# Taking the PSUM banks of the products in turn from six instead of four

## What was changed

The products, the transposes and the scores take their banks in turn from banks 0 to 5 instead of 0 to 3.

```diff
         result, normed = [HA, HW], [HNA, HNB]
 
-        banks, beats = Banks(4), Beats()
+        banks, beats = Banks(6), Beats()
         freed_by = {}
```

## What the kernel has to compute

```python
for l in range(DEPTH):                       # first block, DEPTH = 2
    xn = _rmsnorm(h, pre_norm_g[l])
    proj = xn @ w_in[l] + b_in[l]
    c_h, c_b, c_c, c_z, r_q, r_k, r_v, r_z, g_a, g_b = jnp.split(proj, split_at, axis=-1)
    y_a = _short_conv_branch(c_h, c_b, c_c, c_z, conv_w[l], conv_b[l], w_conv_out[l])
    y_b = _retention_branch(r_q, r_k, r_v, r_z, ret_gn_g[l], w_ret_out[l])
    y = jax.nn.sigmoid(g_a) * y_a + jax.nn.sigmoid(g_b) * y_b
    y = y @ w_o[l]
    h = h + _rmsnorm(y, post_norm_g[l])
...
proj = xn @ w_in[layer]                      # second block, one layer
hq, hf, hi, hgate, gq, gk, gv, glow, ggate = jnp.split(proj, offsets, axis=-1)
...
h = h + (mixed @ w_out[layer]).astype(h.dtype)
hn = rms_norm(h, norm2_g[layer])
h = h + peer_ffn(hn, peer_w_q[layer], peer_sub_keys[layer], peer_u[layer], peer_v[layer]).astype(h.dtype)
...
act = jax.nn.gelu(jnp.einsum('td,thkd->thk', xb, u[expert]), approximate=False)   # in peer_ffn
return jnp.einsum('thk,thkd->td', (g * act).astype(xb.dtype), v[expert])
```

## The kernel as it stood

| what | value |
|---|---|
| time, median of 3 runs | 3504.57 us (3500.77 to 3505.66) |
| the profiled execution's own time | 3497.2 us |
| its span | 3495.9 us |
| TensorE busy (matmul) | 2960.7 us, 85% |
| weight loader busy | 2378.7 us, 68% |
| VectorE busy | 2324.4 us, 66% |
| ScalarE busy | 1245.1 us, 36% |
| GpSimd busy | 1247.2 us, 36% |
| mean granted TensorE clock | 0.952 |

### Profiler output for the unedited kernel

How to read it: one execution, slowest core, us unless ns; L and a number is a source line. 1 busy time by engine, 2 the same in 40 slices (tenths; PEclk the granted TensorE clock), 3 DMA queues, 4 the chain that set the end, 5 groups by cost and what they waited for, 6 DMA issues and landing times.

```text
span 3495.9 us, 46691 instructions
## 1 busy us (share of the span) xinstructions
PE 2960.7 (85%) x18456; PEld 2378.7 (68%) x18456; DVE 2324.4 (66%) x4081; ACT 1245.1 (36%) x1952; POOL 1247.2 (36%) x1028
## 2 busy tenths in 40 slices
PE   7999889999888868998889999988877667777777
PEld 7999789989877858877778877777766222222222
DVE  5555556545557699878778877876968984444442
ACT  4434444443442434433344434344233111111111
POOL 0000000000000001566535565643426777777775
PEclk9999999999999989999989999999988899999999
DMA  5545345644543426999889988887868889999998
GB/s 182 177 156 161 119 159 163 190 153 159 164 157 107 145 92 207 348 328 343 284 296 342 369 335 330 322 290 274 295 208 285 304 307 396 408 408 376 409 409 313
DMA packets 258057, 915.03 MB, mean 262 GB/s; under 512 B 31472, under 2 KB 33168, under 8 KB 257328
## 3 DMA queue, kind: packets, MB, share of 16 engines
q0 software_dynamic: 147456, 536.94, 41.2%
q1 hardware_dynamic: 110384, 375.10, 31.9%
HBM read 897.11 MB, written 14.81 MB: 261 GB/s over the span
## 4 chain that ended last, share of the span: by engine, by line
PE 52%; DVE 20%; POOL 13%; issue 7%; ACT 4%; DMA 3%; SPq 0%; DVEq 0%; ACTq 0%
POOL US L1912 13%; PE PS L482 11%; PE PS L484 10%; PE PS L483 10%; PE PS L526 4%; DVE WL L1270 3%; PE PS L501 3%; PE PS L628 3%; PE PS L502 3%; PE PS L503 3%; DVE US L1300 2%; DMA US<-in_peer_v,IDX 2%; DVE HA L1311 1%; PE PS L599 1%; DVE SC L1348 1%
## 5 line engine op out<-in xcount | busy, mean ns | idle before, releaser
L1912 POOL DMA_INDIRECT US<-in_peer_u,IDX x512 | 636.9, 1244 | 2041.4 <-DVE GW L1408 1309.9
L482 PE MATMUL PS<-XH,WH 128*128 128x256 f32 (+1 forms) x3136 | 921.4, 294 | 62.0 <-DVE WL L1270 31.4
L526 PE MATMUL PS<-US,DG 128*128 128x512 f32 x1448 | 726.5, 628 | 265.3 <-DMA US<-in_peer_v,IDX 203.9
L483 PE MATMUL PS<-XL,WH 128*128 128x256 f32 (+1 forms) x3136 | 899.4, 287 | 0.0
L484 PE MATMUL PS<-XH,WL 128*128 128x256 f32 (+1 forms) x3136 | 899.4, 287 | 0.0
L1270 DVE TENSOR_TENSOR WL<-RAW,WH 128x1024 fp32r<-128x1024 f32 x616 | 740.3, 1217 | 114.5 <-ACT WH L858 113.0
L858 ACT ACTIVATE WH<-RAW 128x1024 fp32r<-128x1024 f32 x616 | 640.5, 1051 | 426.3 <-PE PS L503 219.7
L526 PEld LDWEIGHTS PS<-US,DG 128*128 128x128 f32 x1448 | 255.3, 195 | 683.8 <-ACT DG L892 344.0
L1912 POOL DMA_INDIRECT US<-in_peer_v,IDX x512 | 610.1, 1192 | 192.4 <-issue 146.2
L482 PEld LDWEIGHTS PS<-XH,WH 128*128 128x128 f32 x3136 | 604.0, 193 | 94.4 <-issue 40.5
L483 PEld LDWEIGHTS PS<-XL,WH 128*128 128x128 f32 x3136 | 602.8, 192 | 9.0 <-issue 9.0
(11 more groups left out here) (269 smaller groups left out, 3790.6 us busy)
## 6 DMA issues: line engine op xcount, KB each, us to landing
RAW<-in_halves SPq DMA_DIRECT2D x616, 512.0 KB, 4.5
US<-in_peer_u,IDX POOLq DMA_INDIRECT x512, 6.6
US<-in_peer_v,IDX POOLq DMA_INDIRECT x512, 6.6
HW<-in_x SPq DMA_DIRECT2D x8, 512.0 KB, 4.8
DT<-in_decay SPq DMA_DIRECT2D x16, 256.0 KB, 4.5
BV<-in_b_in SPq DMA_DIRECT2D x16, 256.0 KB, 4.2
values_seen<-VV SPq DMA_DIRECT2D x8, 512.0 KB, 2.7
rows<-HW SPq DMA_DIRECT2D x8, 512.0 KB, 4.0
```

Of the source, the lines that this page charges most:

```text
L482: mm(PS[:, i, 0:hi - lo], wh[:, k, cols], xh[:, k, lo:hi], start=k == 0, stop=False)
L483: mm(PS[:, i, 0:hi - lo], wh[:, k, cols], xl[:, k, lo:hi], start=False, stop=False)
L526: t = mm(ACC[:, 512 * h:512 * h + 512], DG[:, q, :], US[:, s, 512 * h:512 * h + 512], start=n == 0, stop=n == 127)
L1912: pool.e.indirect_dma_start(out=US[:, slot, :], out_offset=None, in_=d["peer_u_2"] if kind == 0 else d["peer_v_2"], in_offset=bass.Indirec ...
```

## Forecast, written ahead of the run

TensorE was taken to bound the kernel up to 2600 us. Of 45.4 us of idle weight loader blamed on four banks, half, 23 us, would stay won: 3504.6 - 23 gives 3481.6 us, range 3463 to 3499 us.

## Timing with the edit

Change in run time: -0.37%.

With six banks the kernel took 3490.16 us (median of 15 runs, 3481.73 to 3507.5) against 3504.57 us for the kernel before, timed beside it (median of 15 runs, 3490.45 to 3522.29). The ratio is 0.9963, with a 95% interval of 0.9946 to 0.998: 7 to 19 us faster. The profiled execution with six banks has a span of 3487.4 us, 8.5 us shorter than the one before, at a granted clock of 0.949 against 0.952.

The account below looks back on a forecast made before the run.

Parts of the forecast that it names:

- the sum itself: Weight loader's idle time priced to four banks: 11.1 + 10.7 + 10.0 + 9.3 + 4.3 = 45.4 us.
- five rows: Weight-loader waits ended by reads of the gate, sub-scores, levels and scores, all claimed as the price of four banks, 45.4 us.
- the half taken off for the ring of weights: TensorE, no longer stopped for banks, soon stops for weights from four halves; of 45.4 us only 23 us stays won.
- The reason given for losing half: ScalarE splits half j + 4 only after the product on half j, VectorE subtracting behind; only 23 of 45.4 us stays.
- the ring of weight halves: Four halves of weights hold plain rows of products before banks do; only scores, turns, levels and sub-scores gain.
- carry through, as forecast: Time won before the last routing moves the end fully, the final 896 us of gathers shifting as a block.
- The feared slowdown: Earlier weight loads crowd DMA engines and VectorE during gathers: 15 us lost, 3520 us; slower by over 0.2%: 0.06.

## Review

### Why the prediction came out right in time, and where its sum was wrong

**What made the kernel faster: the levels of the gated linear attention, and nothing else that the traces show.** This stage scores queries against keys level by level, once in each pass. Laid side by side, it takes 77.7 instead of 81.4 us in the first pass and 113.9 instead of 119.4 us in the second, 9.2 us together; all other stages have the same length within what they scatter without any change. With six banks in the levels alone the two stages took 77.7 and 113.7 us and the kernel a ratio of 0.9975 (0.9955 to 0.9995); with six banks everywhere else and four in the levels they took 81.4 and 119.5 us and the ratio was 0.9983 (0.9963 to 1.0003). The times alone don't part the two runs; the stages do. The timed gain, 14.4 us with an interval of 7 to 19, holds the 9.2 us; what lies beyond them is not tied to any stage and stays open.

**Faster by about 23 us, to 3481.6 us, was forecast; 3490.16 us was measured.** The direction and the range held. The term that was mis-sized is the sum itself: 45.4 us of idle weight loader, from five rows called waits for a bank, of which half was to stay. The stages gave 9.2 us. That the time still fell inside the range is in part luck: the half taken off for the ring of weights happened to cover 26.1 us of rows that held next to no wait for a bank.

**The step that failed is the reading of three of the five rows.** The waits named after the gate's read (ZS, 11.1 us), the sub-scores' read (SC, 10.7) and the scores' read (SX, 4.3) were taken for the price of four banks. At the same weight loads 11.0, 10.5 and 4.3 us remained with six banks, so 0.3 of 26.1 us came back. The first two were waits for the weights' low part, which VectorE makes. The gate's read ended 0.09 us after the weights were ready, on the same semaphore that also tells of the bank's own read, 13 us earlier. When that earlier read got a semaphore of its own, with four banks and no other change, the gate's row vanished, the weights' row of that line went from 34.9 to 46.9 us, and the stops stayed as long as they were. With six banks the three matmul gaps were 4.46, 3.90 and 2.16 us, where they had been 4.46, 3.95 and 2.18; the sub-scores' gaps of the first pass went from 1.24 to 1.47 us each to 1.14 to 1.43 us. In one of these the sub-scores' read ended 0.40 us before the weights were ready, and still gave its name to the weight load's row. The scores' gaps, 0.42 to 0.45 us each, were in the weight loads alone: TensorE's matmuls had no idle time there. What those loads waited for stays open.

The Trainium skill's page "Perfetto Trace Analysis", section "Identifying Dependency Chains", says to look at the semaphores an instruction waits on, and that further conditions may sit in an instruction inserted ahead of it. The trace agrees: at these stops the wait for the weights is an instruction of its own, which in the sub-scores' case ended at 1191.91 us; the weight load behind it, at 1191.93, carries only the readers' semaphore and was named after that.

**The reason given for losing half was right for the products, but those waits were counted as gains first.** A row of plain products was expected to be held by the ring of weight halves, and it was: with six banks everywhere but in the levels no stage gained more than its scatter. ScalarE's waiting for products before splits did not change (163.1 us before, 162.1 after). The same page, in its section "Optimization Strategy", says that the same gap repeating on the engine that should be saturated can mean too little PSUM for the next tile. In the levels the trace agrees: gaps of 0.61, 0.48, 0.42 and 0.38 us, one in each of four levels, ended by the reader of a bank, are gone with six. The sub-scores' gaps repeat as evenly and had another cause.

**Why the levels gained, and why not all of their 19.3 us.** Each level takes up to eight banks: one for each of two units of heads, four for the third, and those of the products set beside them. With four banks a product beside the levels waits until VectorE has read the scores of the first of the third unit's four heads. And the scores of the fourth head wait for the bank of the second unit's, while those of the third run alone. In the first pass both waits are gone with six banks, and one level takes 8.8 us instead of 9.6: some 0.45 us for the stop ahead of the product and 0.34 for the scores, which now run side by side. In the second pass the reading stands behind an expert's work on VectorE, 1.22 us of dot product and 1.28 us of row sum in one case, and TensorE stood for 2.83 us. TensorE that comes late with the next level's scores keeps VectorE waiting; with six banks VectorE's waits for scores fall by 8.8 us (24.1 to 20.4 and 11.2 to 6.1). TensorE then meets the next limit: a level's scores need the keys that VectorE scaled in the level before, and the weight loader's waits for these rise from 1.6 to 15.2 us. In the second pass VectorE is busy for 93% of the stage, which leaves little more for banks to give.

**What was won seems to carry through, as forecast.** The part of the kernel after the last product took 805.5 us before and 806.6 us after in the profiled executions, so there the lead won in the levels arrived at the end nearly whole. One pair of traces doesn't prove it, as this part scatters: it took 811.4 us with six banks in the levels only and 813.9 with four banks and the one semaphore set apart. The medians, 14.4 us shorter with six banks and 9.7 with six in the levels only, bear it out. The feared slowdown, gathers crowding what TensorE's lead brings forward, is not in the traces: no stage after the levels grew beyond what it scatters.

### What to carry to other kernels

More banks pay only where the bank is the last thing waited for, so before a wait is priced, look up when each of its semaphores' updates ended: a row that names a reader on a shared semaphore may stand for something else, which here ended 0.09 us earlier in one case and 0.40 us later in another. Price what is left by the engine that paces the stage; here 19.3 us of the weight loader's idle time were worth 9.2 us, of which VectorE's waits account for 8.8. When an experiment's times can't part two theories, aligned traces of kernels with the same order of instructions can: the levels, some 80 and 115 us long, repeated to 0.2 us, though the longest stages scattered by 5 and 8 us.

### What the runs showed of the hardware that was not expected

A wait for a bank can hide in busy time. The scores of four heads use 64 of the array's 128 rows each, and matmuls of two such heads can run side by side: with six banks pairs of them start 0.01 us apart, and the next pair 0.11 us later. With four banks the fourth head's scores started 0.45 us after the third's in one level, 0.05 us after VectorE had read the bank that they needed; with six banks they started 0.11 us after. TensorE was not idle meanwhile, so no row of waits shows it. The scores of one level and the product behind them, with four banks (start, duration):

```profile
1070.83 2.59 PE L694 MATMUL PS<-Q,K 128*128 128x128 f32 x24
1073.90 0.39 PE L482 MATMUL PS<-XH,WH 128*128 128x256 f32 x1 [0.48 <-DVE SD L1760]
```

and with six:

```profile
1069.28 2.25 PE L694 MATMUL PS<-Q,K 128*128 128x128 f32 x24
1071.46 0.39 PE L482 MATMUL PS<-XH,WH 128*128 128x256 f32 x1
```

In the first pass's levels 84 of the 136 such matmuls start within 0.03 us of another with four banks in the levels, and 120 with six, whatever the rest of the kernel has. The group as a whole (busy time in us and mean ns of one behind the bar, then idle time), with four banks and with six:

```profile
L694 PE MATMUL PS<-Q,K 64*128 64x128 f32 x136 | 13.9, 291 | 1.6 <-DVE SD L1760 1.2 <-DVE K L1803 0.5
```

```profile
L694 PE MATMUL PS<-Q,K 64*128 64x128 f32 x136 | 10.8, 291 | 2.6 <-DVE K L1803 2.6
```

Each takes 291 ns as before, but together they keep TensorE busy for 3.1 us less. So at a granted clock of 1.00 in both kernels the same 660 matmuls of this stage show 76.31 us busy with four banks and 73.55 us with six: of the 3.7 us won, 2.8 us lie in "busy" time. The Trainium skill's page "Perfetto Trace Analysis", section "Identifying the Most-Contended Engine", says that matmul busy time is no good measure of how close a kernel is to roofline, the most that the engine could do. The trace agrees: the work is the same, and its busy time is not.
